# Decoder layer on eight cores: the memory attention multiplies values by output weights first, reads the cache in pairs, and runs in a new order of steps

**Profile.** The page is one execution under the profiler, slowest core; times in us unless marked ns, Lnnn a source line. Parts: engine busy times, 40 slices in busy tenths (PEclk is TensorE's granted clock), DMA queues, the critical chain, the costliest instruction groups (busy, mean ns, idle before and its releaser), DMA issues.

```text
span 2268.5 us, 33173 instructions; the slowest of 8 cores (2253.2 to 2268.5 us)
## 1 busy us (share of the span) xinstructions
PE 2168.2 (96%) x13013; PEld 1109.8 (49%) x13264; DVE 877.5 (39%) x1323; ACT 473.2 (21%) x947; POOL 115.6 (5%) x219
## 2 busy tenths in 40 slices
PE   5999999999999999989998999999999999999998
PEld 2445555555554455544444544454444544445443
DVE  3434677752221142425374122404224042240417
ACT  2333456740000043321343000000000000000013
POOL 0000000000000000111110000000000000000000
PEclk8999999999999999999999999999999999999999
DMA  9433257878669837998982344333443334435324
GB/s 236 141 89 63 38 102 176 181 158 195 104 104 162 174 73 121 150 158 138 173 153 47 66 75 75 60 63 65 75 75 61 62 64 75 75 63 100 62 56 167
DMA packets 47398, 242.46 MB, mean 107 GB/s; under 512 B 5648, under 2 KB 8208, under 8 KB 25616
## 3 DMA queue, kind: packets, MB, share of 16 engines
q0 software_dynamic: 30960, 178.30, 47.3%
q1 hardware_dynamic: 16288, 62.03, 8.3%
HBM read 398.01 MB, written 20.59 MB: 185 GB/s over the span
## 4 chain that ended last, share of the span: by engine, by line
PE 88%; DMA 6%; DVE 2%; issue 2%; ACT 1%; DVEq 0%; SPq 0%; POOL 0%; another core or an unknown queue 0%; ACTq 0%; POOLq 0%
PE PS L342 43%; PE PS L1064 12%; PE PS L834 5%; PE PS L401 5%; PE PS L389 5%; PE PS L752 4%; PE PS L813 3%; PE PS L1037 2%; DMA RA<-cv 2%; PE PS L352 2%; DMA RX<-xs 2%; PE PS L374 1%; PE PS L682 1%; DMA RX<-xprev 1%; PE PS L668 1%
## 5 line engine op out<-in xcount | busy, mean ns | idle before, releaser
L342 PE MATMUL PS<-RH,SL 128*128 128x512 bf16 (+2 forms) x5504 | 920.0, 325 | 9.1 <-DVE RX L1605 2.0
L342 PEld LDWEIGHTS PS<-RH,SL 128*128 128x128 bf16 x5616 | 474.3, 98 | 451.5 <-issue 3.8
L1857 DVE TENSOR_TENSOR RA<-RA,PS 128x512 bf16<-128x512 f32 x132 | 65.3, 549 | 626.0 <-PE PS L342 624.2
L1064 PE MATMUL PS<-SL,RA 128*128 128x512 bf16 x1270 | 280.9, 379 | 2.2 <-DVE RA L1857 0.3
L1910 DVE TENSOR_TENSOR RX<-RX,PS 128x512 f32<-128x512 f32 x360 | 245.9, 687 | 72.5 <-PE PS L1064 52.2
L1424 ACT ACTIVATE RA<-PS 128x512 f32<-128x512 f32 x132 | 55.4, 492 | 908.0 <-PE PS L342 901.3
L1064 PEld LDWEIGHTS PS<-SL,RA 128*128 128x128 bf16 x1296 | 125.7, 98 | 154.7 <-issue 4.9
L389 PE MATMUL PS<-RH,SL 128*128 128x512 bf16 (+2 forms) x790 | 136.3, 324 | 3.0 <-DVE RA L1646 0.8
L752 PE MATMUL PS<-SL,RA 128*128 128x512 bf16 x564 | 126.2, 383 | 5.2 <-DVE RX L1744 4.4
L834 PE MATMUL PS<-SL,RA 128*128 128x512 bf16 x555 | 129.0, 385 | 1.6 <-issue 0.6
L1806 DVE TENSOR_TENSOR RX<-RX,PS 128x512 f32<-128x512 f32 x144 | 96.4, 686 | 51.8 <-PE PS L834 50.9
(11 more groups left out here) (196 smaller groups left out, 1560.9 us busy)
## 6 DMA issues: line engine op xcount, KB each, us to landing
SL<-w_in POOLq DMA_DIRECT2D x24, 1024.0 KB, 12.4
SL<-w_gate POOLq DMA_DIRECT2D x22, 1024.0 KB, 8.3
SL<-w_up POOLq DMA_DIRECT2D x22, 1024.0 KB, 8.0
SL<-w_down POOLq DMA_DIRECT2D x20, 1024.0 KB, 8.2
RA<-ck POOLq DMA_DIRECT2D x32, 512.0 KB, 10.5
RA<-cv POOLq DMA_DIRECT2D x32, 512.0 KB, 13.0
RX<-xp SPq DMA_DIRECT2D x13, 1024.0 KB, 7.6
RX<-xprev SPq DMA_DIRECT2D x8, 1024.0 KB, 18.0
```

The costliest lines, as they stand in the source:

```text
L342: ins = pe.matmul(psf(k, b0 + i, n), w[:, kc, 128 * c:128 * c + 128], src[:, kc, t0:t0 + n], start=kc == 0, stop=kc == KC - 1)
L1064: ins = pe.matmul(psf(k, down_bank(n)), k.hid[:, g % 2, k_, 128 * t:128 * t + 128], w[:, k_, co:co + 512], start=k_ == 0, stop=k_ == 3)
L1857: dve.tensor_tensor(out=k.hid[:, g % 2, i % 4, t0:t0 + n], in0=k.gsb[:, t0:t0 + n], in1=psf(k, bank, n), op=ALU.mult).then_inc(*S["v_hid"] ...
```

**Timings so far.**

- time, median of 3: 2272.62 us (2271.63 to 2445.63)
- profiled execution, its own time: 2270.25 us
- span of that execution, slowest core: 2268.5 us
- spans of the 8 cores: 2253.2 to 2268.5 us
- busy share of the span: TensorE 96%, weight loads 49%, VectorE 39%, ScalarE 21%, GpSimd 5%
- chain that ended last: TensorE 88%, DMA 6%, VectorE 2%, issue 2%, ScalarE 1%
- granted TensorE clock: 0.990 to 0.993 of full speed
- first step of the attention (chain): about 895 us
- last head's eight output tiles (chain): about 1157 to 1198 us, 3.45 us of TensorE work in each

**Reference program.**

```python
def memory_kv(mem, ln_mem_g, w_mk, w_mv):
    hm = rmsnorm(mem, ln_mem_g)
    mk = (hm @ w_mk).reshape(B, N, XA_HEADS, XA_DIM)
    mv = (hm @ w_mv).reshape(B, N, XA_HEADS, XA_DIM)
    return mk, mv                      # both are outputs too (prompt)

def memory_xattn_sublayer(x, ln_g, w_xq, w_xo, mk, mv):
    h = rmsnorm(x, ln_g)
    q = (h @ w_xq).reshape(B, T, XA_HEADS, XA_DIM)
    s = jnp.einsum('bthd,bnhd->bhtn', q, mk) * (XA_DIM ** -0.5)
    p = jax.nn.softmax(s, axis=-1)
    o = jnp.einsum('bhtn,bnhd->bthd', p, mv).reshape(B, T, D_MODEL)
    return x + o @ w_xo
```

**Change tried.** For each head the values of the memory (256 x 512) are multiplied by that head's output weights (512 x 2048) once; the probabilities are then multiplied by that product (256 x 2048), and the heads 2 and 3 are summed in PSUM. For this the memory values are computed transposed, with w_mv in another layout, in four pieces per column block; the store of a column block (`sp.wait_ge(a_mm "vst")`, then the copy out of `mvst`) is issued after the last piece. Sample tokens keep the old order of products. Cache blocks are used two at a time, four 32-column matmul groups side by side. The list of steps has 36 entries in place of 56, and the eight last ones hold the tiles of heads 2 and 3 together.

```diff
-PHASES = (("xq", 1), ("xo", 0), ("xq", 2), ("xo", 1), ("xq", 3), ("xo", 2), ("xo", 3))
-NSTEP = 8 * len(PHASES)
-ATTN_AT = (0, 2, 4, 6, 9, 13, 17, 21, 25, 29, 33, 37, 40, 42, 44, 46)
-CACHE_AT = ((), (0,), (1,), (2, 3), (4,), (5,), (6, 7))
+STEPS = ([(("xq", 1, u), (), ((0, u),)) for u in range(8)]
+         + [(("xq", h + 2, u), ((h, 2 * u), (h, 2 * u + 1)) if u < 4 else (), ((h + 1, 2 * u - 8), (h + 1, 2 * u - 7)) if u >= 4 else ())
+            for h in range(2) for u in range(8)]
+         + [(None, (), ((3, 2 * u), (3, 2 * u + 1))) for u in range(4)]
+         + [(None, ((3, u),), ()) for u in range(8)])
+NSTEP = len(STEPS)
+PAIR = NSTEP - 8
+ATTN_AT = tuple(range(0, 24, 2)) + (24, 25, 26, 27)
+M_FROM = (0, 4, 8, 12, 16, 20, 24, 30, NSTEP)
+CSTEP = [(m, s - M_FROM[m]) for m in range(8) for s in range(M_FROM[m], M_FROM[m + 1])]
+SAMPLE_AT = {9: 0, 17: 1, 25: 2}
+def pairs_at(m, off):
+    return {1: (0,), 2: (1,), 3: (2, 3)}.get(off, ()) if M_FROM[m + 1] - M_FROM[m] == 4 else (off - 1,) if 1 <= off <= 4 else ()
...
-    k.mko, k.mvo = dout("mko", [128, KC, 128]), dout("mvo", [128, D])
+    k.mko, k.mvo = dout("mko", [128, KC, 128]), dout("mvo", [128, KC, 128])
...
-    k.mvb = k.MKV[:, 1, :].rearrange("p (t d) -> p t d", t=2)
-    k.pn = oof.bitcast(BF16)[:, 0:1024].rearrange("p (a t n) -> p a t n", a=2, t=2)
-    k.pT = oof.bitcast(BF16)[:, 1024:2048].rearrange("p (a c l) -> p a c l", a=2, c=2)
+    k.mvT = k.MKV[:, 1, :].rearrange("p (k t) -> p k t", k=KC)
+    k.mvo_oo = oof.bitcast(BF16)[:, 0:4096].rearrange("p (t d) -> p t d", t=2)
+    k.mvo_last = k.MKV[:, :, 0:2048]
...
+    k.pn = [oof.bitcast(BF16)[:, 4096:4608].rearrange("p (t n) -> p t n", t=2), sfb[:, 1536:2048].rearrange("p (t n) -> p t n", t=2)]
+    k.osT = k.RA[:, 8 * T + 8192:8 * T + 8704].rearrange("p (c l) -> p c l", c=4)
+    k.xn3 = [q[:, 0:2, 0:1024] for q in k.qo]
...
-    for t in range(2):
-        if cb > 0:
-            pe.wait_ge(*S["a_mm"].at("v", cb - 1, t))
+    for m in range(4):
+        if cb > 0 or m > 1:
+            pe.wait_ge(*S["a_mm"].at("v", *((cb, m - 2) if m > 1 else (cb - 1, m + 2))))
+        w, c = k.vslot[s0 + m // 2], m % 2
         for kc in range(KC):
-            ins = pe.matmul(psf(k, 4 + t), k.hmT[:, kc, 128 * t:128 * t + 128], k.vslot[s0 + kc // 8][:, kc % 8, :], start=kc == 0, stop=kc == KC - 1)
-        ins.then_inc(*S["p_mm"].tick("v", cb, t))
+            ins = pe.matmul(psf(k, 4 + c, 256), w[:, kc, 128 * c:128 * c + 128], k.hmT[:, kc, :], start=kc == 0, stop=kc == KC - 1)
+        ins.then_inc(*S["p_mm"].tick("v", cb, m))
...
+def mem_out(k, h):
+    return k.mvo_oo if h < 3 else k.mvo_last
+def pe_mem_out(k, pe, h, w, held):
     S, W = k.S, k.W
+    nt, cb = divmod(w, 4)
+    b = 4 + w % 2
     for j in k.wxo[h]:
         pe.wait_ge(*W.landed(j))
-    if u < 8:
-        pe.wait_ge(*S["a_oT"].at(4 * h + u // 2, 1))
-    else:
-        pe.wait_ge(*S["a_sT"].at(h))
+    sig, event = held[b]
+    pe.wait_ge(*S[sig].at(*event))
+    held[b] = ("a_b", (h, w))
+    wo = W.tile(k.wxo[h][cb // 2])
+    for kc in range(4):
+        ins = pe.matmul(psf(k, b), k.mvT[:, 4 * h + kc, 128 * nt:128 * nt + 128], wo[:, kc, 512 * (cb % 2):512 * (cb % 2) + 512], start=kc == 0, stop=kc == 3)
+    ins.then_inc(*S["p_b"].tick(h, w))
+def pe_pv_tile(k, pe, h, u, held):
+    S = k.S
+    heads = (h,) if h < 3 else (2, 3)
+    pe.wait_ge(*S["a_pT"].at(4 * h + u // 2))
+    pe.wait_ge(*S["a_b"].at(h, 7))
     for cb in range(4):
         b = xo_bank(h, u, cb)
         sig, event = held[b]
         pe.wait_ge(*S[sig].at(*event))
         held[b] = ("v_xo", (h, u, cb))
+        for hd in heads:
+            for nt in range(2):
+                ins = pe.matmul(psf(k, b), k.qo[hd % 2][:, 2 + nt, 128 * u:128 * u + 128], mem_out(k, hd)[:, nt, 512 * cb:512 * cb + 512],
+                                start=hd == heads[0] and nt == 0, stop=hd == heads[-1] and nt == 1)
+        ins.then_inc(*S["p_xo"].tick(h, u, cb))
+def pe_xo_sample(k, pe, h, held):
+    S, W = k.S, k.W
+    for j in k.wxo[h]:
+        pe.wait_ge(*W.landed(j))
+    pe.wait_ge(*S["a_sT"].at(h))
+    for cb in range(4):
+        b = xo_bank(h, 8, cb)
+        sig, event = held[b]
+        pe.wait_ge(*S[sig].at(*event))
+        held[b] = ("v_xo", (h, 8, cb))
         w = W.tile(k.wxo[h][cb // 2])
         for kc in range(4):
-            ins = pe.matmul(psf(k, b), k.qo[h % 2][:, kc, 128 * u:128 * u + 128], w[:, kc, 512 * (cb % 2):512 * (cb % 2) + 512],
-                            start=kc == 0, stop=kc == 3)
-        ins.then_inc(*S["p_xo"].tick(h, u, cb))
+            ins = pe.matmul(psf(k, b), k.osT[:, kc, :], w[:, kc, 512 * (cb % 2):512 * (cb % 2) + 512], start=kc == 0, stop=kc == 3)
+        ins.then_inc(*S["p_xo"].tick(h, 8, cb))
...
-        pe.wait_ge(*S["a_ex"].at(i - 1))
+        pe.wait_ge(*S["a_pT"].at(i - 1))
...
-def pe_attn_values(k, pe, i, e2):
-    S = k.S
-    hd = i // 4
-    pe.wait_ge(*S["a_pT"].at(i))
-    if e2 == 1:
-        pe.wait_ge(*S["a_oT"].at(i, 0))
-    elif i > 0:
-        pe.wait_ge(*S["a_oT"].at(i - 1, 1))
-    for k_ in range(2):
-        e0 = 512 * hd + 128 * (2 * e2 + k_)
-        for nt in range(2):
-            ins = pe.matmul(psf(k, 5, 256, 256 * k_), k.mvb[:, nt, e0:e0 + 128], k.pT[:, i % 2, nt, :], start=nt == 0, stop=nt == 1)
-    ins.then_inc(*S["p_pv"].tick(i, e2))
...
+def pe_cache_keys(k, pe, hd, p):
+    S = k.S
+    n = 16 * hd + 2 * p
+    kt = [k.ring[:, (n + b) % 4, :].rearrange("p (i c n) -> p i c n", i=2, c=4) for b in range(2)]
+    for b in range(2):
+        pe.wait_ge(*S["d_c%d" % ((n + b) % 4)].at(n + b))
+    if p == 0:
         pe.wait_ge(*S["a_qx"].at(hd, 3, 1))
         if hd > 0:
             pe.wait_ge(*S["a_sT"].at(hd - 1))
     for dc in range(4):
-        for i in range(2):
-            p0 = 32 * (g0 + i)
-            ins = pe.matmul(k.PS[p0:p0 + 32, 6 + j // 2, 256 * (j % 2):256 * (j % 2) + 256], k.qo[hd % 2][:, dc, TP + p0:TP + p0 + 32],
-                            kt[:, i, dc, :], start=dc == 0, stop=dc == 3)
-    ins.then_inc(*S["p_ss"].tick(hd, b))
-
-
-def pe_cache_values(k, pe, hd, b):
-
-    S = k.S
-    n = 16 * hd + 8 + b
-    j, g0 = b // 2, 2 * (b % 2)
-    vt = k.ring[:, n % 4, :].rearrange("p (i c e) -> p i c e", i=2, c=2)
-    pe.wait_ge(*S["d_c%d" % (n % 4)].at(n))
-    if b == 0:
+        for g in range(4):
+            ins = pe.matmul(k.PS[32 * g:32 * g + 32, 6 + p // 2, 256 * (p % 2):256 * (p % 2) + 256], k.qo[hd % 2][:, dc, TP + 32 * g:TP + 32 * g + 32],
+                            kt[g // 2][:, g % 2, dc, :], start=dc == 0, stop=dc == 3)
+    ins.then_inc(*S["p_ss"].tick(hd, p))
+def pe_cache_values(k, pe, hd, p):
+    S = k.S
+    n = 16 * hd + 8 + 2 * p
+    vt = [k.ring[:, (n + b) % 4, :].rearrange("p (i c e) -> p i c e", i=2, c=2) for b in range(2)]
+    for b in range(2):
+        pe.wait_ge(*S["d_c%d" % ((n + b) % 4)].at(n + b))
+    if p == 0:
         pe.wait_ge(*S["a_pTs"].at(hd))
     for nt in range(2):
-        for i in range(2):
-            p0 = 32 * (g0 + i)
-            ins = pe.matmul(k.PS[p0:p0 + 32, 7, :], k.psT[:, j, nt, p0:p0 + 32], vt[:, i, nt, :], start=j == 0 and nt == 0, stop=j == 3 and nt == 1)
-    ins.then_inc(*S["p_sv"].tick(hd, b))
+        for g in range(4):
+            ins = pe.matmul(k.PS[32 * g:32 * g + 32, 7, :], k.psT[:, p, nt, 32 * g:32 * g + 32], vt[g // 2][:, g % 2, nt, :], start=p == 0 and nt == 0, stop=p == 3 and nt == 1)
+    ins.then_inc(*S["p_sv"].tick(hd, p))
...
+    for step, (xq, pvs, outs) in enumerate(STEPS):
+        m, off = CSTEP[step]
         if off == 1 and m > 0:
             pe_cache_turn(k, pe, m - 1)
-        if step - 2 in ATTN_AT:
-            pe_attn_values(k, pe, ATTN_AT.index(step - 2), 0)
         if step - 1 in ATTN_AT:
             pe_attn_turn(k, pe, ATTN_AT.index(step - 1))
         if step in ATTN_AT:
             pe_attn_scores(k, pe, ATTN_AT.index(step))
-        if what == "xq":
-            pe_xq_half(k, pe, h, u, held)
+        if step == PAIR:
+            pe.wait_ge(*S["a_pT"].at(15))
+            held[3] = ("a_pT", (15,))
+        if xq is not None and pvs:
+            for i in range(2):
+                pe_xq_half(k, pe, xq[1], xq[2], i, held)
+                pe_pv_tile(k, pe, *pvs[i], held)
         else:
-            if h == 3 and u == 0:
-                pe.wait_ge(*S["a_ex"].at(15))
-                held[3] = ("a_ex", (15,))
-            pe_xo_tile(k, pe, h, u, held)
-        for b in CACHE_AT[off]:
-            (pe_cache_keys if m % 2 == 0 else pe_cache_values)(k, pe, m // 2, b)
-        if step - 2 in ATTN_AT:
-            pe_attn_values(k, pe, ATTN_AT.index(step - 2), 1)
-        if what == "xo" and h < 3 and u == 7:
-            pe_xo_tile(k, pe, h, 8, held)
-        if last and u >= LAG:
-            if u == LAG:
-                pe.wait_ge(*S["a_oT"].at(15, 1))
-            pe_norm(k, pe, 26 + u - LAG)
+            if xq is not None:
+                pe_xq_half(k, pe, xq[1], xq[2], None, held)
```

(165 more changed lines are left out.)

59 lines of the change are left out of this document (25 added, 34 removed).

**Forecast.** The prediction took TensorE to bound the kernel almost everywhere. From 2272.6 us, -64 + 18 + 26 + 15 + 7 = +2, and +4 for new waits between banks, gave about 2278 us, range 2242 to 2304.

**After the run.** Change in run time: +2.0%.

The changed kernel takes 2316.53 us (median of 4, 2315.5 to 2319.36) against 2272.12 us before: ratio 1.0201, 95% interval 1.0181 to 1.0221. It is 44 us slower, outside the range given. In some executions the cores of one die show a lower clock and the time is some per cent longer; the ratios leave these out. The profiled execution took 2316.48 us, its span is 2314.5 us.

The account below looks back on a forecast made before the run.

Parts of the forecast that it names:

- transfers "close behind" TensorE: Memory attention: TensorE bounds it, with weight and cache transfers running close behind.
- 64 us: TensorE work saved: 29 us of output matmuls, 19.5 us of prompt value matmuls, 15 us of cache matmuls.
- 26 us for transfers: Attention steps 0 to 23: cache and weight transfers exceed TensorE's work, so 215 us instead of 189, +26.
- 170 GB/s for the queue: Queue rate from 53.3 MB in 78.2% of 400 us; eight of steps 8 to 23 then need 74 us.
- 41 for the last eight: Last eight steps: stay near 41 us, set by VectorE, against 28 us of TensorE work; nothing given back.
- The late output block: Last output block: issued only after step 23 behind four cache blocks, wanted at step 24, +15 us.
- the thin steps: Steps 24 to 27: one softmax group each with little beside it, +7 us.
- The store's stall: Memory values: next block's first copy waits for the store, a 9 us stall in each of two pairs, +18 us.
- 4 + 7 us for such waits: Attention: +4 us for some loss from new waits between banks, +7 us for steps 24 to 27.

**Why the forecast of no change was wrong.**

**Main cause.** The attention is a list of 36 steps; the first 28 (0 to 27) are now paced by the transfers of cache and weights, no longer by TensorE. What the old order did in 260 us takes the new one 288 us, with the queue at 147 and 136 GB/s and 0.87 and 0.74 of the DMA engines' time; with the cache transfers left out (and a second store buffer) the same steps take 229.6 us. To this comes a stall of 19.4 us where the memory values are computed. 28.0 + 19.4 = 47 us; the two spans differ by 46.0 us (2314.5 - 2268.5).

**The step that failed: transfers "close behind" TensorE were priced too low.** The forecast said that TensorE bounds the attention, took 64 us off in full, and added 26 us for transfers in steps 0 to 23, which made 215 us; they took 234.3, so the term was 45 us and not 26. The forecast got there by 170 GB/s for the queue, that is 74 us for eight steps with 12.6 MB. That rate is bytes over the queue's busy time (53.3 MB in 78.2% of 400 us). In place of 74 us, eight steps took 80 and 83 us (between three waits for a cache pair, at 949.7, 1030.0 and 1112.7 us), the second stretch at 0.90 of the DMA engines' time and 152 GB/s, and 82 us still when TensorE's waits were filled with matmuls of no use (0.94, 156 GB/s). In steps 24 to 27 the forecast had no term for the cache at all. The warning stood in the trace of before: TensorE was busy for 247.9 of 260 us, which looks like the only limit, but the same stretch has the DMA engines at 0.91 and 152 GB/s. With the cache transfers left out the old kernel gained only 9 us (2263.15), so TensorE did set its time, yet the transfers were just behind. Taking work off TensorE could move the end only to where the transfers allow.

The parts of the forecast don't meet its sum either. 215 us for steps 0 to 23, 41 for the last eight, and for steps 24 to 27 the 15 + 7 us on top of 21 us of matmuls are 299 us, while 303.6 - 64 + 26 + 15 + 7 is 288 us: 11 us of the 64 had no stage to come from.

**What the 28 us consist of.** Up to step 28 the new kernel moves (147 x 234.3 + 136 x 53.7) / 1000 = 41.7 MB, the old one up to the same point 152 x 260.0 / 1000 = 39.5 MB: 2.2 MB more, the size of two feed-forward blocks, which at 152 GB/s is 14 us. The DMA views of both stretches show them (columns: issues, KB each, median us from issue to landing); beside the same 54 cache and 11 attention weight blocks the changed kernel has

```profile
SL<-w_gate POOLq DMA_DIRECT2D x1, 1024.0 KB, 12.9
SL<-w_up POOLq DMA_DIRECT2D x1, 1024.0 KB, 17.2
```

and the old one none: the slots of head 2's output weights come free in step 25, so two feed-forward blocks are issued ahead of four cache blocks still to come. (The old kernel issued its two at 1156.7 us, just after this stretch and behind those four blocks.) The other 14 us are the lower mean rate, 41.7 MB / 288.0 us = 145 GB/s. This split is arithmetic; no run tested its parts. The queue starts half empty, since a ring of four blocks and four weight slots can't be filled further ahead, and from step 24 on it runs at 0.74. The first 24 us and the stretch behind them:

```profile
914.70:939.00 24.30, 19.87 (x137) 10.32 (x138) 3.44 (x8) 8.74 (x20) 1.86 (x4) 0.93 0.38 66
939.00:1030.00 91.00, 73.41 (x497) 35.06 (x496) 32.15 (x57) 19.68 (x51) 12.36 (x24) 0.92 0.95 160
```

Once it runs it is at 0.90 to 0.95. The read side is the larger one: the page of the changed kernel says "HBM read 398.01 MB" where the queues moved 242.43 MB, as the blocks are read as float32 and written as bf16. Without 60 cache blocks of 0.52 MB it says 335.10 MB, 1.05 MB less for each. By the Trainium skill, "DMA: Bandwidth & Descriptors", section "Bandwidth", a core gets about 358 GB/s of HBM when its neighbour streams too; 160 GB/s written here would be about 320 GB/s read, an estimate by the two element sizes, so the trace lies near that limit and doesn't contradict it.

**The late output block was sized rightly, what followed was not in the sum.** The last head's output weights are requested after step 23, behind cache blocks, and wanted in step 24. TensorE stood for 14.6 us (15 was forecast), and for 6.2 us at the softmax chain of the thin steps (7 were forecast). Two things came on top: another wait of 6.8 us for a cache pair, and matmuls of 26.0 us where the same steps had 21.4 us without the cache transfers, in the main because they ran at the lower clock after the idle times. 21.4 + 14.6 + 6.2 + 6.8 + 4.6 = 53.6 of the 53.7 us. In the chain:

```profile
1149.57 14.54 DMA SL<-w_xo
1164.35 3.58 PE PS L860 x8
...
1183.77 17.80 DMA RA<-ck
1201.70 1.04 PE PS L937 x12
```

The waits feed each other. While TensorE stood for the output block it freed no slot of the ring, so the queue ran empty; then it had a cache pair and the two feed-forward blocks to move before the pair requested at 1183.3 us:

```profile
1164.00:1176.00 12.00, 10.69 (x55) 4.99 (x55) 1.81 (x5) 4.18 (x10) 0.68 (x2) 0.61 0.00 0
1176.00:1202.00 26.00, 13.85 (x111) 7.13 (x113) 8.84 (x16) 9.27 (x19) 3.57 (x7) 0.91 1.00 179
```

The DMA engines go from a share of 0.00 to 1.00. (That these blocks are what the pair waited behind is read from the order of requests; no run moved them alone.)

**The store's stall came out near its forecast, in part by luck.** One store buffer is filled in four pieces before the store leaves, and the next block's first copy waits for it. Two stalls of 9 us were forecast, 18 in all. TensorE stood for 9.8 and 4.8 us, and its matmuls took 4.8 us longer at the lower clock behind the stalls, which the forecast didn't have: 19.4 us together. With a second buffer the stretch took 94.7 us again and the kernel 2299.44 us, 17 us less.

**The saving was sized too large.** With the cache transfers left out of both orders, and with two store buffers in the new one, the kernels took 2263.15 and 2241.11 us: the new order is worth 22 us, not 64. TensorE's busy time in the attention falls by 44 us (287.3 before, 243.0 in that kernel), and part of this goes into waits of the new order, which grow by about 20 us to 29.6: 9.1 us for output blocks, 9.4 for the sample tokens' softmax, the rest in short waits for ScalarE and VectorE. Beside the late output block the forecast had 4 + 7 us for such waits.

That TensorE saved 44 us and not 64 lies in how the rows were read. The busy times of groups overlap, since the next group starts before the last matmul of one has ended. From the kernel before:

```profile
906.43 0.61 PE L895 MATMUL PS<-RA 128*32 128x256 bf16 x8
906.98 0.61 PE L877 MATMUL PS<-oo,MKV 128*128 128x256 bf16 x4
907.43 1.04 PE L851 MATMUL PS<-MKV,RA 128*128 128x256 bf16 x8
917.53 0.64 PE L895 MATMUL PS<-RA 128*32 128x256 bf16 x16
```

The prompt's value matmuls (L877) are busy for 0.61 us, but the next group starts after 0.45. Counted from start to start they cost 14.4 us, not 19.5. The cache matmuls fell from 27.8 to 17.2 us, by 10.6 and not 15: the old order already put two blocks side by side in one place of three (the last line: 16 matmuls in 0.64 us, where 8 take 0.61). The output matmuls that stay cost 6 us more than the old rate of 0.221 us each gives, in part at the lower clock after the waits.

**The clock wasn't in the forecast, and it mattered less than the rows suggest.** The granted clock of steps 24 to 27 is 0.72, where before no stretch of the attention was under 1.00; it falls from 2.4 to 1.2 GHz when TensorE has stood idle: after the 14.6 us without work eight matmuls took 3.57 us, and 1.89 us in the steps behind. The needed matmuls of steps 0 to 27 took 222.7 us, against 203.4 us with the cache transfers left out. The Trainium skill tells of this pattern in "TensorE: Matmul & The Clock Gate", section "HAM oscillation — how this bites in real kernels": waits for DMA between groups of matmuls make each group start at the lower clock. The trace agrees (the eight matmuls above). The section counts that penalty as lost time, and here the measurement decides otherwise: with TensorE's waits filled with matmuls of no use the clock in steps 0 to 23 was 1.00, but eight steps took 82.0 us instead of 82.7, and the whole kernel only 6 us less (2310.43 us), because the transfers set the pace. Averaged over the eight cores the attention gained 4 us by it.

**What to carry to other kernels.**

An engine that is 95% busy need not be the only limit. Before taking work off it, read the DMA share and the rate of that same stretch: at 0.91, as here, the stage can shrink only by what the transfers leave, and a shorter stage needs fewer bytes, more room for requests ahead, or an earlier start. Price transfers by the rate that the queue held over a whole full stretch (here 152 to 160 GB/s), and matmuls from start to start, as busy times of short groups overlap. When an order of steps is packed more tightly, follow each transfer's request: what frees its slot, what stands ahead of it in the queue, how soon it is wanted. A store that leaves only when its buffer is full needs a second buffer as soon as the next piece comes before it has landed (here 7 to 12 us).

**What was not expected of the hardware.**

- Four 32-column groups side by side take the time of two: 16 matmuls of 256 columns over four strips took 0.62 us at full clock in the changed kernel, 8 of them over two strips 0.61 us before. The Trainium skill says in "TensorE: Matmul & The Clock Gate", section "Part 3: Packing small matmuls — row/col tiling", that tiles at different positions of the array compute at the same time; the trace agrees.
- Filling TensorE's waits with about 48 us of matmuls in the attention cost no time and brought its granted clock in steps 0 to 23 from 0.93 to 1.00, yet the kernel gained only 6 us.
- Pairs of 512-column matmuls follow one another as fast as long runs. In the last eight steps of the changed kernel each pair is busy for 0.59 us, but the next starts 0.43 us after it: 0.216 us for each matmul, where a run of 121 took 26.28 us.
